# Projecting the second half of the tokens inside the expert picks, with a ring of seven slots there

**Profiler page.** The page is one execution under the profiler, slowest core; times in us unless marked ns, Lnnn a source line. Parts: engine busy times, 40 slices in busy tenths (PEclk is TensorE's granted clock), DMA queues, the critical chain, the costliest instruction groups (busy, mean ns, idle before and its releaser), DMA issues.

```text
span 3123.6 us, 37687 instructions
## 1 busy us (share of the span) xinstructions
PE 2267.5 (73%) x12468; PEld 996.8 (32%) x12468; DVE 2180.7 (70%) x5274; ACT 1363.6 (44%) x3940; POOL 1236.2 (40%) x1168
## 2 busy tenths in 40 slices
PE   8999686786678667776777667867786677666655
PEld 4444463332233223322332133323332233222211
DVE  1268428776787777777787788767777777776664
ACT  3134233454444444444445454534444444444443
POOL 1000005444444544544444444544454445444442
PEclk9999898988789888898888888987898788887877
DMA  3014329999999999999999999999999999999997
GB/s 134 25 38 162 119 80 389 402 419 421 404 415 412 421 406 416 410 421 419 415 417 420 421 405 410 419 421 395 413 413 421 405 419 415 417 417 421 421 421 324
DMA packets 185711, 1135.36 MB, mean 363 GB/s; under 512 B 19248, under 2 KB 45488, under 8 KB 54192
## 3 DMA queue, kind: packets, MB, share of 16 engines
q0 software_dynamic: 147456, 1073.81, 83.3%
q1 hardware_dynamic: 38064, 59.20, 5.4%
HBM read 1118.25 MB, written 14.68 MB: 363 GB/s over the span
## 4 chain that ended last, share of the span: by engine, by line
DMA 33%; PE 30%; DVE 13%; ACT 6%; POOL 4%; issue 3%; POOLq 0%; DVEq 0%; ACTq 0%
DMA ring_mem<-in_experts,work 33%; PE bank L1299 15%; DVE ring_mem L1109 7%; PE bank L1263 4%; PE bank L1253 4%; POOL ring_mem L689 4%; PE bank L1140 3%; ACT work L863 1%; ACT work L859 1%; ACT L823 1%; PE bank L1232 1%; ACT work L857 1%; PE bank L1300 1%; DVE work L1073 0%; DVE work L1003 0%
## 5 line engine op out<-in xcount | busy, mean ns | idle before, releaser
L689 POOL DMA_INDIRECT ring_mem<-in_experts,work x1024 | 1177.4, 1150 | 1397.7 <-PE bank L1300 1197.7
L1299 PE MATMUL bank<-ring_mem,work 64*64 64x512 f32 x4096 | 1237.9, 732 | 594.1 <-ACT work L863 594.0
L1109 DVE CUSTOM_DVE_ANT_0 ring_mem<-ring_mem,work 128x1024 f32<-128x1024 f32 x1024 | 1252.8, 1223 | 540.6 <-DMA ring_mem<-in_experts,work 539.0
L1300 PE MATMUL bank<-ring_mem,work 64*64 64x512 f32 x4096 | 1238.0, 732 | 0.0
L857 ACT ACTIVATE work<-work 128x1 f32<-128x1 f32 x1024 | 207.2, 202 | 1269.2 <-DVE work L1109 1267.8
L1299 PEld LDWEIGHTS bank<-ring_mem,work 64*64 64x64 f32 x4096 | 295.3, 154 | 1302.2 <-ACT work L863 832.3
L863 ACT ACTIVATE work<-kept,work 128x64 f32<-128x64 f32 x1024 | 357.1, 349 | 33.4
L859 ACT ACTIVATE work<-work 128x1 f32<-128x1 f32 x1024 | 301.6, 295 | 33.2
L1300 PEld LDWEIGHTS bank<-ring_mem,work 64*64 64x64 f32 x4096 | 294.4, 154 | 0.0
L1140 PE MATMUL bank<-work 128*128 128x128 f32 x1080 | 192.7, 318 | 136.6 <-ACT work L778 93.0
L1263 PE MATMUL bank<-late,work 128*128 128x256 f32 x1024 | 252.7, 402 | 9.2 <-DVE work L1007 8.0
(11 more groups left out here) (252 smaller groups left out, 1951.5 us busy)
## 6 DMA issues: line engine op xcount, KB each, us to landing
ring_mem<-in_experts,work POOLq DMA_INDIRECT x1024, 12.1
ring_mem<-in_w_query SPq DMA_DIRECT2D x16, 576.0 KB, 5.0
late<-in_wc SPq DMA_DIRECT2D x16, 512.0 KB, 3.3
kept_tiles<-late SPq DMA_DIRECT2D x12, 512.0 KB, 6.6
work<-kept_tiles SPq DMA_DIRECT2D x42, 128.0 KB, 8.3
x_all<-in_w_out SPq DMA_DIRECT2D x1, 4096.0 KB, 14.1
work<-in_x SPq DMA_DIRECT2D x8, 512.0 KB, 11.8
out<-work SPq DMA_DIRECT2D x8, 512.0 KB, 8.5
```

The lines of the kernel that those rows point to most:

```text
L689: G.indirect_dma_start(ring[k % RING], None, a["experts"], bass.IndirectOffsetOnAxis(ap=pick_now[:, k:k + 1], axis=0)).then_inc(got[k % RI ...
L1109: V.tensor_tensor_reduce(out=row, in0=row, in1=hf_tile[t % 2], scale=1.0, scalar=0.0, op0=ALU.mult, op1=ALU.add, accum_out=dots[:, k:k + 1 ...
L1299: PE.matmul(low_sum[half][high if odd else low], diag[slot][low], row[low], start=(q == 1), stop=(q == PICKS - 1))
L1300: m = PE.matmul(high_sum[half][low if odd else high], diag[slot][high], row[high], start=(q == 1), stop=(q == PICKS - 1))
```

**Starting point.**

| what | value |
|---|---|
| median of three runs | 3129.49 us (3125.86 to 3131.46) |
| profiled execution: its time, its span | 3125.37 us, 3123.6 us |
| busy share of the span: TensorE, VectorE, ScalarE, GpSimd | 73%, 70%, 44%, 40% |
| mean HBM traffic over the span | 363 GB/s |

**Task.**

```python
hn = rms_norm(h, norm_mix_gain)
proj = einsum('bsd,dc->bsc', hn, w_in)
p_in, q_raw, k_raw, v_raw, z, b_raw, a_raw = split(proj)
pool_out = multiscale_pool_mixer(p_in, w_pool, b_pool, pool_scale)   # windows 2, 4, 8, 16, four groups of 128
qkv = silu(causal_depthwise_conv(concat(q_raw, k_raw, v_raw), conv_w))  # 4 taps, 12 blocks of 128 columns
q, k = l2_normalize(q) * HEAD_DIM ** -0.5, l2_normalize(k)
gdn_out = rms_norm(gated_delta_rule_chunked(q, k, v, g, beta), o_gain) * silu(z)
h = h + einsum('bsc,cd->bsd', concat(pool_out, gdn_out), w_out)
hf = rms_norm(h, norm_ffn_gain)
# expert layer, per block of 128 tokens: 8 heads, 16 picks each
experts, gates = top-16 product keys of hf       # 16384 experts
u, vv = expert_u[experts], expert_v[experts]     # 1024 floats each
h = h + sum_k gates * gelu(dot(hf, u)) * vv
out = rms_norm(h, norm_final_gain)
```

**Modification.** The front now projects only tokens 0 to 511 (tiles 0 to 3), 16 units of 512 tokens, fully unrolled, with the decay terms folded in; the normalized tokens 512 to 1023 are written to HBM. The other half is done as 32 units (two passes of 256 tokens, 16 column blocks each), one for every head of 16 picks, during the picks of tiles 0 to 3: TensorE projects the unit, ScalarE copies, applies SiLU, square and square root, VectorE does the convolution, reciprocal and pool sums, and ScalarE issues the loads of the weights and the stores. Room for their tiles comes from the ring: it has seven slots for the first 560 picks and eight after them. The two broadcast gain rows are replaced by columns that TensorE spreads into PSUM, and the steps of DeltaNet and projection for the next tile start six picks later.

```diff
 RING = 8
-GROUP = 4
+EARLY_RING = 7
+FRONT = 4
+PASS = 2
+UNITS = 16
+GROWN = (TILES - FRONT) // PASS * UNITS
+WIDEN = 35 * TOPK
 LOW = -3.0e38
-WORK = 9952
+WORK = 9888
+EXTRA = 2086
...
+                for n in range((TILES - FRONT) // PASS):
+                    first = FS + n * PW
+                    sp.dma_start(hn_tiles[n, :, :].rearrange("p (d s) -> p d s", d=DB),
+                                 hn_t.rearrange("p (d s) -> p d s", d=DB)[:, :, first:first + PW]).then_inc(hn_stored, 16)
+                for u in range(4, UNITS):
+                    sp.wait_ge(proj_made, u - 3)
+                    sp.dma_start(wc[u % 4], a["wc"][(u + 4) % UNITS, :, :]).then_inc(wc_in[u % 4], 16)
                 sp.dma_start(w_out, a["w_out"]).then_inc(w_out_in, 16)
...
+                def project(u):
+                    pe.wait_ge(wc_in[u % 4], 16 * (u // 4 + 1))
+                    if u > 3:
+                        pe.wait_ge(raw_kept, u - 3)
+                    for d in range(DB):
+                        m = PE.matmul(bank[u % 4], wc[u % 4][:, d * P:(d + 1) * P], hn_t[:, d * SEQ:d * SEQ + FS],
+                                      start=(d == 0), stop=(d == DB - 1))
+                    m.then_inc(proj_made, 1)
+                def second(u):
+                    if u < 8:
+                        pe.wait_ge(square_made, u + 1)
+                        if u > 1:
+                            pe.wait_ge(norm_root, u - 1)
+                        PE.matmul(bank[4 + u % 2], ones, square[u % 2], start=True, stop=True).then_inc(square_sum, 1)
+                    elif u >= 12:
+                        g = u - 12
+                        pe.wait_ge(pool_w_in, 16)
+                        pe.wait_ge(sums_made, u + 1)
+                        if g > 1:
+                            pe.wait_ge(pool_kept, g - 1)
+                        PE.matmul(bank[4 + g % 2], w_pool[:, g * P:(g + 1) * P], diff[g % 2], start=True, stop=True).then_inc(pooled, 1)
+                project(0)
+                project(1)
+                pe.wait_ge(small_in, 80)
+                pe.wait_ge(dec_made, 1)
+                PE.matmul(bank[6][:, 0:TH], causal, log_dec, start=True, stop=True)
+                PE.matmul(bank[6][:, TH:2 * TH], after, log_dec, start=True, stop=True).then_inc(sums_done, 1)
+                for u in range(2, UNITS):
+                    project(u)
+                    second(u - 2)
+                second(UNITS - 2)
+                second(UNITS - 1)
...
+                for u in range(2, UNITS):
+                    keep_raw(u)
+                    if u - 1 < 12:
+                        silu(u - 1)
+                    if u - 2 < 8:
+                        norm_sqrt(u - 2)
+                    if u == 11:
...
+                for u in range(2, UNITS):
+                    if u < 12:
+                        conv(u)
+                    else:
+                        pool_sums(u - 12)
+                    if u - 2 < 8:
+                        norm(u - 2)
+                    if u - 13 >= 0:
+                        pool_out(u - 13)
+                pool_out(3)
...
-        FIRST_SLOT = (7, 39)
+        FIRST_SLOT = (13, 45)
-        PROJECT = (69, 71, 74, 76)
-        RESIDUAL, NEXT_SUM, NEXT_MEAN, NEXT_ROOT, QUERY, TURN, TURNED = 78, 79, 80, 81, 82, 83, 85
+        PROJECT = (75, 77, 80, 82)
+        RESIDUAL, NEXT_SUM, NEXT_MEAN, NEXT_ROOT, QUERY, TURN, TURNED = 84, 85, 86, 87, 88, 89, 91
+        FFN_GAIN, FIN_GAIN = 86, 8
...
+        def slot(g):
+            return g % EARLY_RING if g < WIDEN else (g - WIDEN + EARLY_RING) % RING
+        landed, turns = [], [0] * RING
+        for g in range(TILES * PICKS):
+            turns[slot(g)] += 16
+            landed.append(turns[slot(g)])
...
-                                pool.wait_ge(X["used"], t * PICKS + j * TOPK + (USED0 + k - RING + 1))
-                                G.indirect_dma_start(ring[k % RING], None, a["experts"],
-                                                     bass.IndirectOffsetOnAxis(ap=pick_now[:, k:k + 1], axis=0)).then_inc(got[k % RING], 16)
+                                g = t * PICKS + j * TOPK + k
+                                if g == WIDEN:
+                                    pool.wait_ge(U["projected"], GROWN)
+                                pool.wait_ge(X["used"], USED0 + g + 1 - (EARLY_RING if g < WIDEN else RING))
+                                G.indirect_dma_start(ring[slot(g)], None, a["experts"],
+                                                     bass.IndirectOffsetOnAxis(ap=pick_now[:, k:k + 1], axis=0)).then_inc(got[slot(g)], 16)
...
+                def load_unit(w):
+                    if w < GROWN:
+                        act.dma_start(w_now, a["wc"][(w % UNITS + 4) % UNITS, :, :]).then_inc(U["weights_in"], 16)
+                def unit(w, k):
+                    m, i, now = w - 1, (w - 1) % UNITS, w % UNITS
+                    if k == 2 and 0 <= m < GROWN:
+                        act.wait_ge(U["summed"], m + 1)
+                        if i < 12:
+                            if m > 0:
+                                act.wait_ge(U["stored"], 16 * m)
+                            A.activation(unit_now[:, 0:PW], sum_now[:, PAD:], ACT.Silu).then_inc(U["silu_made"], 1)
+                            if i < 8:
+                                act.wait_ge(U["silu_made"], silus(w))
+                                A.activation(raw_now[:, PAD:], unit_now[:, 0:PW], ACT.Square).then_inc(U["square_made"], 1)
+                        else:
+                            load_unit(w)
+                    if k == 7 and 0 <= m < GROWN and i < 8:
+                        act.wait_ge(U["second"], seconds(w))
+                        A.activation(sum_now[:, PAD:], bank[2][:, PW:], ACT.Sqrt, bias=eps_col).then_inc(U["root_made"], 1)
+                    if k == 11 and w < GROWN:
+                        act.wait_ge(U["projected"], w + 1)
+                        if w > 0:
+                            act.wait_ge(U["raw_kept"], w)
+                        old = kept_history(now)
+                        n = old.shape[1]
+                        A.activation(raw_now[:, PAD - n:PAD], old, ACT.Copy).then_inc(U["history_read"], 1)
+                        if w < UNITS:
+                            act.wait_ge(U["history_read"], w + 1)
+                            A.activation(old, bank[2][:, PW - n:PW], ACT.Copy)
+                        A.activation(raw_now[:, PAD:], bank[2][:, 0:PW], ACT.Copy).then_inc(U["raw_kept"], 1)
+                        if now < 12:
+                            load_unit(w + 1)
+                        else:
+                            act.wait_ge(U["second"], seconds(w))
+                            act.dma_start(w_pool_now, a["w_pool"][:, (now - 12) * P:(now - 11) * P]).then_inc(U["w_pool_in"], 16)
+                        if w == UNITS - 1:
+                            act.dma_start(hn_now, hn_tiles[1, :, :]).then_inc(U["hn_in"], 16)
+                    if k == 11 and 0 <= m < GROWN:
+                        first = FRONT + m // UNITS * PASS
+                        if 8 <= i < 12:
+                            act.wait_ge(U["silu_made"], silus(w))
+                        else:
+                            act.wait_ge(U["done"], seconds(w))
+                        if i < 12:
+                            to = kept_tiles[i // 4, first:first + PASS, i % 4 // 2, :, i % 2 * P:(i % 2 + 1) * P]
+                        else:
+                            to = pool_tiles[first:first + PASS, :, (i - 12) * P:(i - 11) * P]
+                        act.dma_start(to.rearrange("t p k -> p t k"),
+                                      unit_now[:, 0:PW].rearrange("p (t k) -> p t k", t=PASS)).then_inc(U["stored"], 16)
...
+                def unit(w, k):
+                    m, i, now = w - 1, (w - 1) % UNITS, w % UNITS
+                    if 0 <= m < GROWN and i < 8:
+                        if k == 8:
+                            dve.wait_ge(U["root_made"], squares(w))
+                            vc.mark(V.reciprocal(sum_now[:, PAD:], sum_now[:, PAD:]))
+                        if k == 9:
+                            vc.settle()
+                            V.tensor_tensor(unit_now[:, 0:PW], unit_now[:, 0:PW], sum_now[:, PAD:], ALU.mult).then_inc(U["done"], 1)
+                    if 0 <= m < GROWN and i >= 12 and k == 8:
+                        g = i - 12
+                        dve.wait_ge(U["second"], seconds(w))
+                        dve.wait_ge(U["stored"], 16 * m)
+                        V.tensor_scalar(unit_now[:, 0:PW], bank[2][:, PW:], b_pool[:, g:g + 1], pool_scale[:, g:g + 1], ALU.add, ALU.mult).then_inc(U["done"], 1)
+                    if w >= GROWN or k < 12:
+                        return
+                    step = k - 12
+                    if step == 0:
+                        dve.wait_ge(U["raw_kept"], w + 1)
+                        if w > 0:
```

(214 more changed lines are left out.)

263 lines of the change are left out of this document (70 added, 193 removed).

**Effect.** The edit hardly moved the run time (-0.49%).

The changed kernel took 3114.94 us, the median of five runs (3108.58 to 3123.21), against 3129.49 us before: a ratio of 0.9951, 95% interval 0.9935 to 0.9968. It is faster, by 14.5 us where 41 were forecast. The execution that was profiled is the slowest of the five, 3123.21 us, so sums from its trace come out some 8 us above the median.

A forecast was written before the change was run, and what follows sets the result against it. The prediction took TensorE to bound the projection ahead of the picks and the DMA engines to bound the kernel from the seventh slice on. It summed 3129 - 120 + 67 + 12 = 3088 us, between 3060 and 3135 us.

The forecast's parts named there:

- The front: Projection ahead of the picks, bound by TensorE: half of its 512 matmuls go, taking 120 us off the path.
- The bytes of the units: Pick stage with full DMA engines: 23.6 MB of added loads and stores at 2.85 us per MB cost 67 us.
- The ring: Gathers of the picks: one slot less mainly shortens the queue; 12 us added for moments when it runs dry.
- The strongest rival: Picks: slot's round stays 20.3 us, 560 picks take 2.90 us each, 203 us more, about 3280 us; slower 0.14.
- A quarter of it: Picks with seven slots: a quarter of the 203 us more would already pass the time before.
- the DMA share: Seventh slice on: nine tenths or more in every slice, taken to mean the kernel is bound by full DMA engines.
- The engine work of the units: Pick stage: the engines' work of the 32 units mostly fits beside the gathers; no time was added for it.

**Why the prediction named the right side and missed the size.**

The measured time, 3114.94 us, is faster than the 3129.49 us before and inside the forecast range of 3060 to 3135 us, but the gain is 14.5 us where the sum said 41. The kernel is faster because its picks start 127 us earlier; that so little of this is left has the seven-slot ring as its main cause. Put alone into the kernel before, with no byte and no operation added, it made 3179.30 us of 3130.89 (ratio 1.0144, 1.0121 to 1.0166), 48 us more; and with eight slots throughout, the changed kernel took 3069.08 us (ratio 0.9807, 0.9793 to 0.9820) instead of 3114.94, 46 us less, of which at most 6 belong to two loads which that run lacks.

**The front: halving the projection ahead of the picks takes 120 us off the path.** Right, a little small. The first gather was issued at 344.26 us instead of 471.69, 127 us earlier.

**The bytes of the units: 67 us, paid in full.** A little large, and about right only with eight slots. The units' queue took 59 us for 22.02 MB. With eight slots the changed kernel moved 414 GB/s over a millisecond of picks, against 415 in the kernel before; at that rate the 20.98 MB then on the units' queue are 51 us (an estimate), and the first 560 gathers lasted 1495.8 us, 55 more than before. So the bytes were paid about in full there. With seven slots they were not: leaving out 11.5 MB of weight loads, about 28 us of DMA time, gave back 11 us. The Trainium skill says in "DMA: Bandwidth & Descriptors" (Issuing engines are not separate DMA queues) that transfers started by different engines end up on the same 16 DMA engines and interleave. By that rule a load issued from ScalarE is not free beside GpSimd's gathers; the trace with eight slots agrees, with its unchanged rate and its 55 us.

**The ring: "one slot less should mainly shorten the queue", 12 us.** This is the step that failed; its term was mis-sized by 36 us, as the missing slot cost 48. The argument was that a gather lands 12.1 us after issue, nearly five picks' worth of queue, and that a queue can give up one. With seven slots put alone into the kernel before, a pick took 1497.3 / 560 = 2.67 us against 1441.2 / 560 = 2.57. A slot's round (from one gather into it to the next) thus fell from 8 x 2.57 = 20.6 to 7 x 2.67 = 18.7 us, not to the 18.0 us that keep the pace: of the 2.6 us that it had to give up, 1.9 were spare and 0.7 were not. The strongest rival, that the round does not shrink at all (2.90 us a pick, 203 us more), pointed the right way with about four times the size. A quarter of it was said to pass the time before already; with the other terms as forecast it comes to 3127 us, just under it.

**A row that misled: the DMA share.** It stood at nine tenths or more in every slice of the picks but the last, and this was read as engines that have no room to lose. With seven slots alone it fell from 1.01 to 0.99 over a millisecond while the rate fell from 415 to 398 GB/s; with the eighth slot back the changed kernel went from 0.99 and 399 GB/s to 1.01 and 414. The Trainium skill says in "Perfetto Trace Analysis" (Identifying the Most-Contended Engine) that occupancy misleads for the 16 DMA engines and that HBM utilization, which goes by throughput, is to be read instead; these rows agree.

**A cost that had no term: the later steps.** The change also starts DeltaNet, output projection and what follows for the next tile six picks later. That alone made the kernel before 21 us slower (3151.60 us), with 28 more table loads (ACT_TABLE_LOAD) on ScalarE, 36 us of its time, as an Exp then stands alone between two Gelus; how much of the 21 us they make is not shown. In the part of the changed kernel with eight slots it is seen too: 1198.0 us for the last 464 gathers, 1181.9 with the steps put back and the gains read from SBUF. In the whole kernel with seven slots, putting them back gained nothing (3118.01 us), as the first 560 gathers grew by 11 us. So the costs of ring, bytes and steps do not simply add up here.

**The engine work of the units mostly fits beside the gathers.** The runs agree. With eight slots and the steps put back, the kernel took 3059.29 us, where the front's 127 us and the bytes at 58 us gave a sum of 3061: nothing was left for engine work, as long as the bytes are paid in full.

What stays open: the later steps were not tried without their table loads, and why the first 560 gathers grew when the steps were put back under seven slots was not found. That the missing slot leaves moments with too few gathers under way fits the lower rate at nearly the same share, but no row here counts the gathers in flight.

**What to carry to other kernels.**

A buffer taken from a ring is not paid out of waiting time just because the landing time looks like queue: price it by the round of a slot. Had the round of 20.6 us stayed as it was, seven slots would have cost 0.37 us a pick; they cost 0.10 here, about a quarter, and with 48 us that was still more than the 41 us that the whole change was to gain. When a change moves work under a transfer-bound stage, look first for the room in something other than the ring that feeds the stage; here the room for the units' tiles cost about 40 us of the 127 that their moving gained. Judge a transfer-bound stretch by its GB/s beside the same stretch of another run, not by its busy share. And when steps are moved between the picks, count ScalarE's table loads again.

**What the runs showed of the hardware that was not expected.**

The DMA share hardly tells 398 from 415 GB/s: it read 0.99 and 1.01. With seven slots alone in the kernel before, the packets of the gathers, the same bytes, took 82.5% of 3183.6 us, 2627 us, against 2602 us with eight; in the changed kernel they took 84.1% of 3121.4 us, 2625 us, against 2606 us with eight slots. So a part of the loss sits inside the packets' own times; why is not shown. And moving the same steps by six picks, with no step added, changed the kernel by 21 us and brought 28 more ScalarE table loads of 1.28 us, although every engine's mean busy time stayed well below the span.
